# Inverting the chunk matrices of a gated DeltaNet layer: two block levels on 32x32 tiles of TensorE

## The edit

In the first two levels the products over the whole 128 rows, of which a mask (`level`) kept the wanted blocks, become products of 32x32 blocks, each on the tile of TensorE that its rows and columns name. From 16 to 32 there are four blocks on the diagonal per chunk, with 16 moving columns each; a mask of one column (`odd_rows`) is left. From 32 to 64 there are two blocks off the diagonal per chunk, with 32 moving columns; the evictions there are plain copies, and the transpose into `u_inv` reads PSUM. The last level is the same but writes bank 3. The warm-up matmuls at the start alternate between two places of bank 5.

```diff
-            for _ in range(n):
-                nc.tensor.matmul(bank(5, 0, P), ones[:], ones[:], start=True, stop=True)
+            for i in range(n):
+                nc.tensor.matmul(bank(5, P * (i % 2), P), ones[:], ones[:], start=True, stop=True)
...
+        def even_odd(b):
+            return slice(64 * b, 64 * b + 32), slice(64 * b + 32, 64 * b + 64)
+        def five(n):
+            return bank(5, 0, n * NC).rearrange("p (c n) -> p c n", c=NC)
...
-                    for c in range(NC):
-                        last = nc.tensor.matmul(bank(5, 64 * c, 64), n_T[:, c], t_even[:, c, :, 0],
-                                                start=True, stop=True)
-                    last.then_inc(T[now].sem, 1)
-                if t == first + 2:
-                    wait(pe, T[now + "_ev"], h, 1)
-                    for c in range(NC):
-                        last = nc.tensor.matmul(bank(5, 64 * c, 64), src[:, c], w_off[:, c], start=True, stop=True)
-                    last.then_inc(T[x].sem, 1)
+                for c in range(NC):
+                    for b in range(4):
+                        r = slice(32 * b, 32 * b + 32)
+                        last = nc.tensor.matmul(five(16)[r, c], n_T[r, c, r], t_inv[r, c, 32 * b:32 * b + 16],
                                                 start=True, stop=True)
+                last.then_inc(T["w16"].sem, 1)
+            if t == first + 2:
+                wait(pe, T["w16_ev"], h, 1)
+                for c in range(NC):
+                    for b in range(4):
+                        r = slice(32 * b, 32 * b + 32)
+                        last = nc.tensor.matmul(five(16)[r, c], u_base[r, c, r], w_off[r, c, :16], start=True, stop=True)
+                last.then_inc(T["x16"].sem, 1)
+            if t == first + 6:
+                wait(pe, T["u32_ev"], h, 1)
+                for c in range(NC):
+                    for b in range(2):
+                        e, o_ = even_odd(b)
+                        last = nc.tensor.matmul(five(32)[o_, c], n_T[e, c, o_], t_inv[e, c, e], start=True, stop=True)
+                last.then_inc(T["w32"].sem, 1)
+            if t == first + 8:
+                wait(pe, T["w32_ev"], h, 1)
+                for c in range(NC):
+                    for b in range(2):
+                        e, o_ = even_odd(b)
+                        last = nc.tensor.matmul(five(32)[o_, c], u[o_, c, o_], w_off[o_, c, :32], start=True, stop=True)
+                last.then_inc(T["x32"].sem, 1)
...
-                    last = nc.tensor.matmul(bank(5, 64 * c, 64)[half[1]], n_T[half[0], c, half[1]],
+                    last = nc.tensor.matmul(bank(3, 64 * c, 64)[half[1]], n_T[half[0], c, half[1]],
...
-                    nc.vector.tensor_tensor(w_off[:], five, level[:, i].unsqueeze(1).to_broadcast([P, NC, 64]),
-                                            ALU.mult).then_inc(T[now + "_ev"].sem, 1)
-                if t == first + 2:
-                    wait(v, T[x], h, 1)
-                    even = t_inv[:].rearrange("p c (b t s) -> p c b t s", t=2, s=s)[:, :, :, 0]
-                    nc.vector.tensor_tensor(even, five.rearrange("p c (b s) -> p c b s", s=s), even,
-                                            ALU.add).then_inc(T[tn].sem, 1)
+                nc.vector.tensor_tensor(w_off[:, :, :16], five(16), odd_rows.unsqueeze(2).to_broadcast([P, NC, 16]),
+                                        ALU.mult).then_inc(T["w16_ev"].sem, 1)
+            if t == T_INV + invert + 4:
+                wait(v, T["x16"], h, 1)
+                for b in range(4):
+                    r = slice(32 * b, 32 * b + 32)
+                    x = t_inv[r, :, 32 * b:32 * b + 16]
+                    last = nc.vector.tensor_tensor(x, five(16)[r], x, ALU.add)
+                last.then_inc(T["t16"].sem, 1)
+            if t == T_INV + invert + 8:
+                wait(v, T["w32"], h, 1)
+                nc.vector.tensor_copy(w_off[:, :, :32], five(32)).then_inc(T["w32_ev"].sem, 1)
+            if t == T_INV + invert + 10:
+                wait(v, T["x32"], h, 1)
+                e, o_ = even_odd(0)
+                nc.vector.tensor_copy(t_inv[o_, :, e], five(32)[o_]).then_inc(T["t32"].sem, 1)
             if t == T_INV + invert + 11:
-                wait(v, T["t32"], h, 1)
-                for p in range(2):
-                    top, low_ = slice(64 * p, 64 * p + 32), slice(64 * p + 32, 64 * p + 64)
-                    last = nc.vector.transpose(u_inv[h % 2][top, :, low_], t_inv[low_, :, top])
+                for b in range(2):
+                    e, o_ = even_odd(b)
+                    last = nc.vector.transpose(u_inv[h % 2][e, :, o_], five(32)[o_])
```

More of the change, by code:

```diff
@@ L111 @@
 KEPT = P + 12 * HB + 4 * KT + 1
-PRE = 2 * P + 2 * 64 + P + 2 * HB
+PRE = 2 * P + NC + P + 2 * HB
 def state_step(step):
@@ L239, in build @@
         pre = sb(pa, "pre", [P, PRE])
-        mask, level, sums, par = split_columns(pre, (2 * P, 2 * 64, P, 2 * HB))
-        mask, level = (x.rearrange("p (a b) -> p a b", a=2) for x in (mask, level))
+        mask, odd_rows, sums, par = split_columns(pre, (2 * P, NC, P, 2 * HB))
+        mask = mask.rearrange("p (a b) -> p a b", a=2)
         w_ba_fr = sb(pa, "w_ba_fr", [P, KT, 4 * HB], FR)
@@ L463, in pe_delta @@
             u = u_inv[h % 2]
[L464 to L472, removed]
-                    for c in range(NC):
-                        last = nc.tensor.matmul(bank(5, 64 * c, 64), n_T[:, c], t_even[:, c, :, 0],
-                                                start=True, stop=True)
-                    last.then_inc(T[now].sem, 1)
-                if t == first + 2:
-                    wait(pe, T[now + "_ev"], h, 1)
-                    for c in range(NC):
-                        last = nc.tensor.matmul(bank(5, 64 * c, 64), src[:, c], w_off[:, c], start=True, stop=True)
-                    last.then_inc(T[x].sem, 1)
+            first = T_INV + invert + 2
@@ new lines, in pe_delta @@
+            if t == first:
+                wait(pe, T["t_ev"], h, 1)
+                pe.wait_ge(base_back, 16 * NB * (h + 1))
+                wait(pe, T["bounded"], after, 3)
+                for c in range(NC):
+                    for b in range(4):
+                        r = slice(32 * b, 32 * b + 32)
+                        last = nc.tensor.matmul(five(16)[r, c], n_T[r, c, r], t_inv[r, c, 32 * b:32 * b + 16],
+                                                start=True, stop=True)
+                last.then_inc(T["w16"].sem, 1)
@@ L492, in pe_delta @@
                 for c in range(NC):
-                    last = nc.tensor.matmul(bank(5, 64 * c, 64)[half[0]], w_off[half[1], c],
+                    last = nc.tensor.matmul(bank(3, 64 * c, 64)[half[0]], w_off[half[1], c],
                                             u[half[1], c, half[1]], start=True, stop=True)
@@ L702, in act_delta @@
                 wait(act, T["w64"], h, 1)
-                nc.scalar.activation(w_off[half[1]], bank(5).rearrange("p (c n) -> p c n", c=NC)[half[1]],
+                nc.scalar.activation(w_off[half[1]], bank(3).rearrange("p (c n) -> p c n", c=NC)[half[1]],
                                      ACT.Copy).then_inc(T["w64_ev"].sem, 1)
@@ L707, in act_delta @@
                 nc.scalar.activation(u_inv[h % 2][half[0], :, half[1]],
-                                     bank(5).rearrange("p (c n) -> p c n", c=NC)[half[0]],
+                                     bank(3).rearrange("p (c n) -> p c n", c=NC)[half[0]],
                                      ACT.Copy).then_inc(T["u_done"].sem, 1)
@@ L891, in dve_delta @@
                 turn_blocks(t_inv, u_base).then_inc(T["t_ev"].sem, 1)
[L892 to L898, removed]
-                    nc.vector.tensor_tensor(w_off[:], five, level[:, i].unsqueeze(1).to_broadcast([P, NC, 64]),
-                                            ALU.mult).then_inc(T[now + "_ev"].sem, 1)
-                if t == first + 2:
-                    wait(v, T[x], h, 1)
-                    even = t_inv[:].rearrange("p c (b t s) -> p c b t s", t=2, s=s)[:, :, :, 0]
-                    nc.vector.tensor_tensor(even, five.rearrange("p c (b s) -> p c b s", s=s), even,
-                                            ALU.add).then_inc(T[tn].sem, 1)
+            if t == T_INV + invert + 2:
+                wait(v, T["w16"], h, 1)
+                if h:
+                    wait(v, T["u128"], h - 1, 1)
+                nc.vector.tensor_tensor(w_off[:, :, :16], five(16), odd_rows.unsqueeze(2).to_broadcast([P, NC, 16]),
+                                        ALU.mult).then_inc(T["w16_ev"].sem, 1)
@@ L1889, in shape_constants @@
     mask = np.concatenate([np.where(j > i, FAR, -FAR), np.where(j >= i, FAR, -FAR)], 1)
-    n = np.arange(64)[None, :]
-    level = np.concatenate([i // s == 2 * (n // s) + 1 for s in (16, 32)], 1)
-    return [x.astype(f) for x in (np.eye(P), mask, level, i <= j)]
+    odd_rows = np.repeat(i // SUB % 2, NC, 1)
```

(5 more changed lines are left out.)

## The computation

```python
kb = k * beta[..., None]
vb = v * beta[..., None]
gc = jnp.cumsum(g, axis=-1)
decay = jnp.exp(jnp.where(tril, gc[..., :, None] - gc[..., None, :], -jnp.inf))
A = jnp.where(strict, jnp.einsum('bhncd,bhnmd->bhncm', kb, k) * decay, 0.0)
T = lax.linalg.triangular_solve(A + eye, jnp.broadcast_to(eye, A.shape), left_side=True,
                                lower=True, unit_diagonal=True)
u = T @ vb
w = T @ (kb * jnp.exp(gc)[..., None])
```

## Where the time went without the edit

| | |
|---|---|
| time, median of 3 runs | 820.27 us (817.91 to 822.71) |
| profiled execution, its own time | 797.91 us |
| profiled execution, span of the slowest core (core 6) | 795.7 us |
| spans of the eight cores | 785.2 to 795.7 us |
| PE (TensorE matmul) busy | 765.0 us (96%), 5,826 records |
| PEld (weight load) busy | 728.4 us (92%), 5,826 records |
| DVE (VectorE) busy | 379.9 us (48%) |
| ACT (ScalarE) busy | 291.2 us (37%) |
| POOL (GpSimd) busy | 31.3 us (4%) |
| mean granted TensorE clock of core 6 | 0.981 |

### Its profile

One profiled execution on the slowest core, in us unless ns is written; L12 is line 12 of the kernel. 1 busy time (PEld: TensorE's weight loads), 2 busy tenths in 40 slices (PEclk: granted clock), 3 DMA queues, 4 the chain that ended last, 5 costly groups with the idle time before them and its releaser, 6 DMA issues. The chain is left out here.

```text
span 795.7 us, 14483 instructions; the slowest of 8 cores (785.2 to 795.7 us)
## 1 busy us (share of the span) xinstructions
PE 765.0 (96%) x5826; PEld 728.4 (92%) x5826; DVE 379.9 (48%) x974; ACT 291.2 (37%) x724; POOL 31.3 (4%) x18
## 2 busy tenths in 40 slices
PE   8999979999999999999999999999999999999996
PEld 7889969999999998999998999898988899999996
DVE  4676765668666576766754432126323232222101
ACT  5537441634537264352622232233423312200111
POOL 0020101020111101010000000000000000000000
PEclk9999988999999999999999999999979999999999
DMA  9301030210112120012323243799933386899980
GB/s 267 128 2 53 7 87 8 61 34 11 54 32 60 35 61 15 26 56 59 95 54 83 57 140 88 233 304 333 336 124 118 108 287 226 271 292 299 290 293 29
DMA packets 48731, 101.70 MB, mean 128 GB/s; under 512 B 22292, under 2 KB 26648, under 8 KB 48024
## 3 DMA queue, kind: packets, MB, share of 16 engines
q1 hardware_dynamic: 48088, 98.23, 40.4%
q10 hardware_dynamic: 576, 2.54, 0.9%
HBM read 94.07 MB, written 6.67 MB: 127 GB/s over the span
## 5 line engine op out<-in xcount | busy, mean ns | idle before, releaser
L321 PE MATMUL ps<-hT_hi,w_lo 128*128 128x342 f32 (+3 forms) x576 | 203.4, 353 | 1.3 <-DVE hT_lo L769 1.2
L322 PE MATMUL ps<-hT_lo,w_hi 128*128 128x342 f32 (+3 forms) x576 | 182.9, 318 | 0.0
L323 PE MATMUL ps<-hT_hi,w_hi 128*128 128x342 f32 (+3 forms) x576 | 182.4, 317 | 0.0
L321 PEld LDWEIGHTS ps<-hT_hi,w_lo 128*128 128x128 f32 x576 | 109.6, 190 | 4.1 <-issue 1.8
L322 PEld LDWEIGHTS ps<-hT_lo,w_hi 128*128 128x128 f32 x576 | 109.8, 191 | 0.7
L323 PEld LDWEIGHTS ps<-hT_hi,w_hi 128*128 128x128 f32 x576 | 109.2, 190 | 0.0
L726 ACT ACTIVATE v_dec<-ps,cold 128x128 f32<-128x128 f32 x64 | 23.5, 367 | 92.3 <-PE ps L519 92.3
L824 DVE SCALAR_TENSOR_TENSOR kT<-raw,kept,kT 128x324 f32<-128x324 f32 (+2 forms) x72 | 45.8, 636 | 15.4 <-ACT raw L650 13.9
L734 POOL TENSOR_TENSOR w_lo<-ring_a,w_hi 128x1024 fp32r<-128x1024 f32 x12 | 28.7, 2395 | 274.4 <-ACT w_hi L583 274.4
L824 DVE SCALAR_TENSOR_TENSOR vT<-raw,kept,vT 128x324 f32<-128x324 f32 (+2 forms) x63 | 35.3, 570 | 5.2 <-ACT raw L650 4.0
L1618 PE MATMUL ps<-h,kT 128*128 128x130 f32 x320 | 37.6, 274 | 0.0
(11 more groups left out here) (315 smaller groups left out, 1380.4 us busy)
## 6 DMA issues: line engine op xcount, KB each, us to landing
kT<-in_w SPq DMA_DIRECT2D x49, 512.0 KB, 5.5
ring_c<-in_w SPq DMA_DIRECT2D x48, 512.0 KB, 5.3
ring_a<-in_w SPq DMA_DIRECT2D x40, 512.0 KB, 4.2
vT<-in_w SPq DMA_DIRECT2D x13, 512.0 KB, 5.2
x_buf<-in_x SPq DMA_DIRECT2D x3, 1368.0 KB, 12.8
bias<-in_bias SPq DMA_DIRECT2D x2, 960.0 KB, 20.8
bias<-in_bias ACTq DMA_DIRECT2D x2, 960.0 KB, 10.4
out_K<-stage SPq DMA_DIRECT2D x6, 171.0 KB, 3.9
```

What stands on the lines that cost most here:

```text
L321: nc.tensor.matmul(out, w_l, x_h, start=start, stop=False)
L322: nc.tensor.matmul(out, w_h, x_l, start=False, stop=False)
L323: return nc.tensor.matmul(out, w_h, x_h, start=False, stop=stop)
```

## A guess before measuring

TensorE's occupancy in the head loop was taken as the bound. 820.3 - 16 (overlap) + 5 (tile-shape changes) gave 809 us, 825 without overlap; the likeliest single figure was 813 us, range 798 to 832 us.

## On the chip

Change in run time: -3.3%.

| | before | after |
|---|---|---|
| time, median of 10 runs each | 819.89 us (798.59 to 829.70) | 788.64 us (769.89 to 793.49) |
| ratio of like runs | | 0.9665, 95% interval 0.9616 to 0.9715 |
| span of the profiled execution, slowest core | 795.7 us | 771.4 us (core 1) |
| PE records | 5,826 | 6,850 |
| PE busy | 765.0 us | 733.2 us |

Some executions run with one die at a lower clock and take some per cent longer; the ratio leaves them out, and 0.9665 of 819.89 us is 27.5 us less. The prediction was 813 us, range 798 to 832: the direction held, and the gain was four times as large as forecast.

A forecast was written before the change was run, and what follows sets the result against it.

The forecast's parts named there:

- What bounds the kernel: Middle of the head loop: TensorE busy 97.17 of 100 us, so its time in four changed groups per head counts.
- The old cost: Four groups per head before the change: 107 ns a record, 512 records over eight heads, 54.7 us.
- The rate of 32x32 records: Changed groups, 1,536 records: between 25 and 61 ns each; with overlap near 25 ns, 38.4 us, a gain of 16 us.
- the floor of issue: TensorE: 25 ns between records, read from 12 records with four weight columns and one moving column.
- case with overlap: Changed groups: different tiles overlap, rate nears 25 ns, gain of 16 us, kernel at 809 us; given the better odds.
- The case without overlap: Changed groups: work scaled from 61 ns gives 31 ns plus overhead, about 36 ns a record; no gain, kernel at 825 us.
- Changing the tile shape: Into another tile shape and back around each changed group: 0.1 to 0.2 us a group, 3 to 6 us for 32.
- loses a few microseconds, but TensorE hardly waits there: VectorE in the changed levels: shorter masking products, four partition-wise additions for one; a few microseconds less, hardly any TensorE wait.

## Review

### Why the gain was four times the forecast

**The main cause.** The kernel gained 27.5 us (3.35%) because products on different 32x32 tiles overlap in TensorE. Three times as many matmul records fit in less than half of the time: 64 records in 0.73 us and 32 in 0.69 us, where 16 whole-array records took 1.90 us. With the same products ordered so that eight in a row use one tile, the kernel took 0.9985 (0.9958 to 1.0012) of the time before, that is, all of the gain was gone. The clock is no rival: the mean granted clock over the eight cores was 0.988 before and after.

**What bounds the kernel: right.** The prediction took TensorE's occupancy in the head loop as the measure. After the change TensorE is still busy 97.02 of 100 us in the middle of the loop, and the loop ends about 30 us earlier.

**The old cost: right.** 107 ns a record, 54.7 us for 512 records. The distances of 1.87 and 1.90 us across a group say the same.

**The rate of 32x32 records: the step that failed.** The prediction took 25 ns a record as "the floor of issue", from 12 records with four weight columns and one moving column, and priced full overlap at that rate: 1,536 records, 38.4 us, a gain of 16 us. But all of those 12 records loaded the same four columns of the array (their outputs all start at partition 0), so their spacing is that of one place in the array and no bound for several. Even its case with overlap, 809 us, was therefore a gain of only 11 us, and 813 us was a figure between that case and the one without. Measured: 27 and 29 ns when successive records share a tile, 8.7 ns with four tiles in turn (27/8.7 = 3.1 times faster) and 16 ns with two (29/16 = 1.8 times). The groups therefore take 1024 x 8.7 + 512 x 16 ns = 17.1 us in place of 38.4. This term of the sum was 21 us too large, and the forecast gain 21 us too small. The Trainium skill, in "TensorEngine Tiling (Array Packing)", section "Key Properties", states that tiles operate independently and can load and multiply in parallel; the two loop orders show it. The case without overlap was forecast as 825 us, with 36 ns a record. With eight products in a row on one tile the kernel took 0.9985 of the time before, 1.2 us less where 5 us more were forecast. That this came so near is in part luck: at 27 and 29 ns the records took 1024 x 27 + 512 x 29 ns = 42.5 us, 12 us less than the 54.7 us assumed, and a wait of 4.4 us that the prediction had left out hid a part of that.

**Changing the tile shape: right, at its upper end.** Forecast 0.1 to 0.2 us a group. After, the 0.90 us across a group of the first level hold 0.155 us of the projection's own pace and 64 x 8.7 ns = 0.56 us of records; 0.19 us is left. For 32 groups it is 6 us. The first projection matmul behind a group also waits 0.27 us for its successor, against 0.24 us before, 1 us in all. The Trainium skill, in the same section "Key Properties" of "TensorEngine Tiling (Array Packing)", says that a change of tiling mode drains TensorE, and this gap agrees with it.

**VectorE "loses a few microseconds, but TensorE hardly waits there": wrong in its second half.** VectorE's busy time fell by only 3.3 us: the masking products and the second level's evictions became shorter, but in the first level one addition of 692 ns became four of 287 ns. The four stand, with a transpose of 1.25 us, ahead of the state update of another head, which TensorE needs. Its wait for that update rose from 4.1 us (4.0 on one core) to 8.6 us on every core. Changing only the first level brought the wait, changing only the second did not (4.1 us), and with one addition of 292 ns in place of the four it was back at 3.9 us. The shorter groups of TensorE are not what brought it: with eight products in a row on one tile, where a first-level group took longer than before the change (2.08 against 1.87 us across it), the wait was still 7.7 to 8.5 us. So the four additions, 0.5 us longer per head than the one before, cost about 4.5 us of the gain through this wait. Putting them together to one of 292 ns, 0.9 us less per head, shortened the span of four cores with the same clock in both by 6.8 us (774.6 to 767.8), of which the wait is 4.5 to 4.8.

**The account.** 16 groups shorter by 0.97 us and 16 by 1.04 us are 32.2 us; less 1 us behind the groups and 4.5 us of new wait, 26.7 us remain, and 27.5 us were measured. The same count explains the order with eight products in a row on one tile: 16 groups longer by 0.21 us (2.08 against 1.87) and 16 shorter by 0.64 us (1.26 against 1.90) are 6.9 us; less 1 and 4.4 us, 1.5 us remain, and 1.2 us were measured (0.15% of 808.59). The first level alone gives 16 x 0.97 - 0.5 - 4.6 = 10.4 us, measured 10.9; the second alone 16 x 1.04 - 0.5 = 16.1 us, measured 18.2 with an interval of 4 us to each side. What is left over is within the intervals. That four additions in place of one were worth 6.8 us, and not only the 4.5 us of this wait, would leave 2 us more open, which these intervals cannot tell. The count takes one group of each level as the measure for all, and leaves out a second wait, for `neg_r`, that varies from core to core (1.5 to 5.3 us after, 2.3 to 4.2 before).

### What to carry to other kernels

Block products smaller than the array gain in two ways on their own tiles: a record took 27 to 29 ns in place of 107, and neighbours in the program that sit on different tiles overlap, down to 8.7 ns. Here the first way alone brought nothing, as there were three times as many records. Put successive products on different tiles; the order of two loops decided here between 3.35% and nothing. And count the extra instructions that the blocks' evictions need: four short ones took longer than the one long one that they replaced, and half a microsecond more in front of a recurrence came back as a wait of about that length in each head.

### What the runs showed of the hardware that was not expected

- The overlap needs only different column groups. With all products in rows 0 to 31 and the outputs in four (or two) groups of 32 partitions, the groups were busy 5.8 and 5.5 us, exactly as with blocks on the diagonal, and the kernel took 0.9688 of the time before. The Trainium skill, in "TensorE: Matmul & The Clock Gate", section "Part 3: Packing small matmuls — row/col tiling", lets a weight load overlap running matmuls only where the row group differs; the measured pace of 8.7 ns in one row group goes against it, and the measurement decides.
- One record lasts 0.18 us whether its neighbours come 8.7 or 27 ns apart; durations told nothing here, and starts everything.
- A VectorE operation on 32 partitions and 128 elements took 287 ns, one on 128 partitions and 128 elements 292 ns: its time follows the elements per partition, so splitting by partition multiplies it.
